# Five convolution taps made on ScalarE, two weight blocks split, and five waits moved, in a two-block transformer kernel

**Profile.** One profiled execution on the slowest core, in us unless ns is written; L12 is line 12 of the kernel. 1 busy time (PEld: TensorE's weight loads), 2 busy tenths in 40 slices (PEclk: granted clock), 3 DMA queues, 4 the chain that ended last, 5 costly groups with the idle time before them and its releaser, 6 DMA issues.

```text
span 1244.4 us, 16137 instructions
## 1 busy us (share of the span) xinstructions
PE 1234.6 (99%) x6320; PEld 1047.8 (84%) x6320; DVE 804.5 (65%) x1208; ACT 654.4 (53%) x987; POOL 31.5 (3%) x36
## 2 busy tenths in 40 slices
PE   9999999999999999999999999999999999999997
PEld 8888888888888888899978887888888888888886
DVE  5655556868757555578999765655557675755455
ACT  7545546668574444464536646544445654644442
POOL 0000000010000000000001000000001000000000
PEclk9999999999999999999999999999999999999999
DMA  9755555552355555544344634655554443565540
GB/s 366 275 186 181 190 181 192 164 193 85 111 176 182 191 191 189 186 158 181 105 169 167 214 111 174 202 189 190 189 190 152 170 153 119 194 229 186 187 169 34
DMA packets 60747, 219.95 MB, mean 177 GB/s; under 512 B 6657, under 2 KB 7937, under 8 KB 60033
## 3 DMA queue, kind: packets, MB, share of 16 engines
q1 hardware_dynamic: 60528, 218.68, 51.4%
q10 hardware_dynamic: 144, 0.26, 0.1%
HBM read 217.86 MB, written 1.05 MB: 176 GB/s over the span
## 4 chain that ended last, share of the span: by engine, by line
PE 95%; DVE 3%; ACT 2%; issue 0%; DMA 0%; POOL 0%; DVEq 0%; ACTq 0%
PE bank L1991 26%; PE bank L1993 26%; PE bank L1992 26%; PE bank L2043 2%; PE bank L2013 2%; PE bank L2242 2%; PE bank L2044 1%; PE bank L2391 1%; PE bank L2352 1%; PE bank L2212 1%; DVE w_lo L1175 1%; PE bank L2363 1%; DVE arena L1832 1%; PE bank L2024 1%; PE bank L2384 0%; ACT xs L795 0%
## 5 line engine op out<-in xcount | busy, mean ns | idle before, releaser
L1175 DVE TENSOR_TENSOR w_lo<-w_raw,w_hi 128x1024 fp32r<-128x1024 f32 x385 | 472.5, 1231 | 346.6 <-ACT w_hi L633 345.4
L633 ACT ACTIVATE w_hi<-w_raw 128x1024 fp32r<-128x1024 f32 x385 | 406.2, 1058 | 429.1 <-PE bank L1993 406.1
L1991 PE MATMUL bank<-w_hi,x_hl 128*128 128x512 f32 (+2 forms) x908 | 356.2, 392 | 0.3 <-DVE w_lo L1175 0.3
L1993 PE MATMUL bank<-w_hi,x_hl 128*128 128x512 f32 (+2 forms) x908 | 351.5, 387 | 0.0
L1992 PE MATMUL bank<-w_lo,x_hl 128*128 128x512 f32 (+2 forms) x908 | 351.2, 387 | 0.0
L1993 PEld LDWEIGHTS bank<-w_hi,x_hl 128*128 128x128 f32 x908 | 170.5, 188 | 34.5
L1991 PEld LDWEIGHTS bank<-w_hi,x_hl 128*128 128x128 f32 x908 | 170.6, 188 | 33.9 <-issue 0.5
L1992 PEld LDWEIGHTS bank<-w_lo,x_hl 128*128 128x128 f32 x908 | 170.7, 188 | 33.0
L1991 PE MATMUL bank<-w_hi,h_hi 128*128 128x512 f32 (+1 forms) x364 | 142.0, 390 | 0.0
L1993 PE MATMUL bank<-w_hi,h_lo 128*128 128x512 f32 (+1 forms) x364 | 141.3, 388 | 0.0
L1992 PE MATMUL bank<-w_lo,h_hi 128*128 128x512 f32 (+1 forms) x364 | 141.2, 388 | 0.0
(11 more groups left out here) (322 smaller groups left out, 1379.9 us busy)
## 6 DMA issues: line engine op xcount, KB each, us to landing
w_raw<-weights_d SPq DMA_DIRECT2D x394, 512.0 KB, 3.3
arena<-ln_rows_d SPq DMA_DIRECT2D x3, 1024.0 KB, 5.4
arena<-weights_d SPq DMA_DIRECT2D x4, 512.0 KB, 4.7
arena<-late_d SPq DMA_DIRECT2D x1, 1056.0 KB, 6.4
arena<-first_d SPq DMA_DIRECT2D x2, 512.0 KB, 5.5
xs<-x_d SPq DMA_DIRECT2D x2, 512.0 KB, 7.4
kv_mem<-mem_d SPq DMA_DIRECT2D x1, 1024.0 KB, 11.6
out_d<-kv_mem SPq DMA_DIRECT2D x4, 256.0 KB, 2.0
```

What stands on the lines that cost most here:

```text
L633: nc.scalar.activation(w_hi[:, slot(b), :], w_raw[:, b % RAW, :], ACT.Copy).then_inc(hi_ready, 1)
L1175: nc.vector.tensor_tensor(w_lo[:, slot(b), :], w_raw[:, b % RAW, :], w_hi[:, slot(b), :].bitcast(F32), ALU.subtract).then_inc(lo_ready, 1)
L1991: nc.tensor.matmul(out, wh, xh, start=start, stop=False, skip_group_check=True)
L1993: return nc.tensor.matmul(out, wl, xh, start=False, stop=stop, skip_group_check=True)
```

**Starting point.**

- median of 3 runs: 1246.39 us (1246.32 to 1246.51)
- the profiled execution's own time: 1246.24 us
- its span in the trace: 1244.4 us, granted clock 0.999
- PE (TensorE) busy: 1234.6 us, 99%
- DVE (VectorE) busy: 804.5 us, 65%
- ACT (ScalarE) busy: 654.4 us, 53%
- chain that ended last: PE 95%, DVE 3%, ACT 2%

**Task.**

```python
h = x @ w_in
q, f_pre, i_v, g, a, a_gate = jnp.split(h, [...], axis=-1)
...
o = hgrn2_chunked(heads(q), heads(k), heads(i_v), heads(log_f))
...
u = a * jax.nn.sigmoid(a_gate)
u = lax.conv_general_dilated(u, cv_w, window_strides=(1,), padding=[(CV_K - 1, 0)],
    dimension_numbers=('NWC', 'WIO', 'NWC'), feature_group_count=CV_CH) + cv_b
u = jax.nn.silu(layer_norm(u, cv_ln_g, cv_ln_b))
y = jnp.concatenate([o, u], axis=-1) @ w_out
...
for l in range(2):
    y = hybrid_ab_mixer(x, ...) if l % 2 == 0 else multiscale_pool_mixer(x, ...)
    x = layer_norm(ALPHA * x + y, ln_mix_g[l], ln_mix_b[l])
    x = layer_norm(ALPHA * x + memory_cross_attention(x, mem_n, ...), ln_xa_g[l], ln_xa_b[l])
    x = layer_norm(ALPHA * x + swiglu_ffn(x, ...), ln_ffn_g[l], ln_ffn_b[l])
```

**Change tried.** Blocks 14 and 15 of the stream `ab_in` (two of the query's) leave `WHOLE` and are split like the others. Of the convolution's 31 taps the last five are now made by ScalarE as products of all four chunks, into two buffers in turn (`ag`, and the place of `hg`), and VectorE adds each set of four with one instruction; the other taps are placed anew. Five waits are moved: behind the convolution's last taps a block's split is put between them; the two halves of the second mixing norm (8) are normalised one right behind the other, with the split behind both; one split in the first attention comes two heads later; the first pair of chunks of the x that goes into the last two feed-forwards is rounded chunk by chunk; and the last quarter of the output is stored in two parts, the second by ScalarE's queue.

```diff
-WHOLE = [FIRST["ab_in"] + n for n in (0, 1, *range(10, 16), 20)]
+WHOLE = [FIRST["ab_in"] + n for n in (0, 1, *range(10, 14), 20)]
...
+        TAP_MADE = 5
+        tap_buf = [ag, flat(hg).rearrange("p (c s) -> p c s", s=S)]
...
-        XH_PART = ((0, 2), (2, 4), (4, 6), (6, 8))
+        XH_PART = ((0, 1), (1, 2), (2, 4), (4, 6), (6, 8))
...
         KV_FILL = (0, 1, 2, 3, 4, 9, 11)
+        KV_SPLIT = (1, 2, 3, 4, 7, 10, 12)
+        Y_PARTS = ((0, slice(0, HALF)), (0, slice(HALF, D)), (1, slice(0, HALF)), (1, slice(HALF, D - S)), (1, slice(D - S, D)))
...
@@ scalar: ln_x
-                    for k, (a, b) in enumerate(XH_PART):
-                        if v in (6, 9) and c == b - 1:
+                    for a, b in XH_PART:
+                        if v in (6, 9) and c % 2 and a // 2 == c // 2:
                             act.wait_ge(xn_ready, XN[v] + DC * t + b)
                             nc.scalar.activation(x_hi[:, a:b, s], xs[:, a:b, 0, s], ACT.Copy).then_inc(xh_ready, 1)
...
@@ scalar: first attention
-                if i - 1 in KV_FILL:
-                    m = KV_FREE + KV_FILL.index(i - 1)
+                if i in KV_SPLIT:
+                    m = KV_FREE + KV_SPLIT.index(i)
                     mem_blocks(0, m, m + 1)
...
@@ scalar: recurrent heads
+            def make_taps(j):
+
+                if j == 0:
+                    act.wait_ge(u_ready, CC)
+                if j >= 2:
+                    act.wait_ge(tap_added, j - 1)
+                k = CV_K - TAP_MADE + j
+                for c in range(CC):
+                    nc.scalar.activation(tap_buf[j % 2][:, c, :], ub[:, c, k:k + S], ACT.Copy, scale=col("cv_w", c * CV_K + k)
+                                         ).then_inc(tap_made, 1)
+
+            for j in range(3):
+                make_taps(j)
+
             for h in range(HG_HEADS):
                 if h == HG_HEADS - 2:
+                    act.wait_ge(tap_added, 4)
                     done(FIRST["ab_g"] + 3)
...
+                if h < 2:
+                    make_taps(3 + h)
                 if 0 < h < HG_HEADS - 1:
                     blk()
...
@@ scalar: second mixing norm
             ln_norm(8, 0)
-            blk()
             ln_norm(8, 1)
+            blk()
...
             token_ffn(3, FFN4)
+            t, w = Y_PARTS[4]
+            act.wait_ge(y_row, 5)
+            act.dma_start(out[:, t, w], y_rows[:, t, w]).then_inc(out_done, 16)
...
@@ vector
+            def add_taps(j):
+
+                dve.wait_ge(tap_made, CC * (j + 1))
+                settle()
+                nc.vector.tensor_tensor(flat(conv), flat(conv), flat(tap_buf[j % 2]), ALU.add).then_inc(tap_added, 1)
+                dve.wait_ge(tap_added, j + 1)
...
-            ahead = (0, 0, 2, 1, 3, 0, 0, 0, 0, 0, 0, 27, 8, 0, 1, 11, 0, 0, 4, 4)
+            ahead = (0, 0, 2, 1, 3, 0, 0, 0, 0, 0, 0, 21, 8, 0, 1, 11, 0, 0, 4, 4)
...
             masked_scores()
-            conv_taps(9)
+            conv_taps(6)
+            add_taps(0)
...
                 if h >= 2:
                     blk()
-                conv_taps((5, 5, 3, 1)[h])
+                for j in ((1,), (2, 3), (4,), ())[h]:
+                    add_taps(j)
+                conv_taps((2, 0, 0, 1)[h])
...
+            conv_taps(4)
+            blk()
             conv_taps(CC * CV_K)
-            blk()
             blk()
...
-            mark(ln_part(8, 0, 0))
-            ln_stats(8, 0)
+            for t in range(2):
+                mark(ln_part(8, 0, t))
+                ln_stats(8, t)
             ln_norm(8, 0)
-            blk()
-            mark(ln_part(8, 0, 1))
-            ln_stats(8, 1)
             ln_norm(8, 1)
+            blk()
             blk()
```

More of the change, by code:

```diff
@@ L407, in build @@
         row_in, y_set = sems("row_in y_set")
+        tap_made, tap_added = sems("tap_made tap_added")
         LN = {v: k for k, v in enumerate((5, 6, 7, 8, 9, 10))}
@@ L414, in build @@
         AHEAD_AT = {FIRST["xa_q0"] + 4: (0, FIRST["mem1c"]), FIRST["xa_q1"] + 4: (1, FIRST["mem1e"])}
-        FILL = {v: n for v, n in ((0, 0), (1, 8), (2, 16), (3, 24), (4, 32), (5, 40), (6, 44), (8, 52), (9, 56))}
-        XH = {v: 40 + n for v, n in ((5, 0), (6, 4), (8, 12), (9, 16))}
+        FILL = {v: n for v, n in ((0, 0), (1, 8), (2, 16), (3, 24), (4, 32), (5, 40), (6, 44), (8, 54), (9, 58))}
+        XH = {v: 40 + n for v, n in ((5, 0), (6, 4), (8, 14), (9, 18))}
         XN = {5: 0, 6: 8, 7: 24, 8: 32, 9: 40}
-        XH_PART = ((0, 2), (2, 4), (4, 6), (6, 8))
+        XH_PART = ((0, 1), (1, 2), (2, 4), (4, 6), (6, 8))
+        NX = len(XH_PART)
+        X_PART = [k for k, (a, b) in enumerate(XH_PART) for _ in range(a, b)]
         LN_COL = {5: 0, 6: 16, 7: 32, 8: 8, 9: 24}
@@ L561, in _ @@
                 sp.dma_start(w_raw[:, b % RAW, :], w_d[b]).then_inc(raw_in[b % RAW], 16)
[L562 to L566, removed]
+            for n, (t, w) in enumerate(Y_PARTS[:4]):
+                sp.wait_ge(y_row, n + 1)
+                sp.dma_start(out[:, t, w], y_rows[:, t, w]).then_inc(out_done, 16)
+            sp.wait_ge(out_done, 16 * 5)
         @block.gpsimd
@@ L1143, in _ @@
             ln_norm(8, 0)
+            ln_norm(8, 1)
             blk()
-            ln_norm(8, 1)
             mem_blocks(1, 10, 14)
@@ L1465, in last_rows @@
                 dve.wait_ge(rooted, ROOT[10, t])
-                for h in range(2):
-                    w = slice(h * HALF, (h + 1) * HALF)
-                    dve.wait_ge(vec_chain, chain[0] - 1 + h)
+                for w in (w for part, w in Y_PARTS if part == t):
+                    dve.wait_ge(vec_chain, chain[0] - 1 + (w.start >= HALF))
                     nc.vector.scalar_tensor_tensor(y_rows[:, t, w], y_mid[:, t, w], ln_r[:, t:t + 1], ln_rows[:, 1, w],
@@ L1512, in ln_norm, with ln_lo @@
                                         ).then_inc(nd_ready, 1)
-            def ln_lo(v, t, lo=0, hi=4):
+            def ln_lo(v, t, lo=0, hi=NX):
                 s = slice(t * P, (t + 1) * P)
@@ L1517, in ln_lo @@
                     c = slice(*XH_PART[k])
-                    dve.wait_ge(xh_ready, XH[v] + 4 * t + k + 1)
+                    dve.wait_ge(xh_ready, XH[v] + NX * t + k + 1)
                     low(x_lo[:, c, s], xs[:, c, 0, s], x_hi[:, c, s], xl_ready)
@@ L1611, in memory_attention @@
                 ln_norm(v, 0)
-                ln_lo(v, 0, 0, 1)
+                ln_lo(v, 0, 0, 2)
                 ln_stats(v, 1)
-                ln_lo(v, 0, 1, 3)
+                ln_lo(v, 0, 2, 4)
                 ln_norm(v, 1)
-                ln_lo(v, 0, 3, 4)
+                ln_lo(v, 0, 4, NX)
                 blk()
@@ L1741, in _ @@
                     softmax_out(i - 1, HEADS[i - 1])
-                if i - 2 in KV_FILL and i < NH - 1:
+                if i - 1 in KV_SPLIT and i < NH - 1:
                     blk()
@@ L1756, in _ @@
                     blk()
-                if i == NH + 1 and i - 2 in KV_FILL:
+                if i == NH + 1 and i - 1 in KV_SPLIT:
                     blk()
@@ L1820, in conv_taps @@
             def conv_taps(n):
-                for _ in range(min(n, CC * CV_K - sum(taps))):
-                    c = [c for c in range(CC) if taps[c] < CV_K and sum(taps) >= comes[c]]
+                for _ in range(min(n, CC * (CV_K - TAP_MADE) - sum(taps))):
+                    c = [c for c in range(CC) if taps[c] < CV_K - TAP_MADE and sum(taps) >= comes[c]]
                     c = min(c, key=lambda i: (i == last[0], taps[i]))
@@ L1832, in conv_taps @@
                         ins = nc.vector.scalar_tensor_tensor(conv[:, c, :], src, w, conv[:, c, :], ALU.mult, ALU.add)
-                    if k < CV_K - 1:
+                    if k < CV_K - TAP_MADE - 1:
                         mark(ins)
@@ L2266, in token_ffn @@
                     token_turns(range(b0, b0 + 4), PB[0:2], [(2 * i, 2 * i + 1) for i in range(4)], x_hi, x_lo, True, True,
-                                ready=lambda c, t: pe.wait_ge(xl_ready, FILL[V_IN[f]] + 4 * t + c // 2 + 1),
+                                ready=lambda c, t: pe.wait_ge(xl_ready, FILL[V_IN[f]] + NX * t + X_PART[c] + 1),
                                 between=lambda: ln_turn(V_IN[f], 1), ahead=AHEAD)
```

**After the run.** Change in run time: +0.29%.

The changed kernel takes 1250.07 us (median of 8 runs, 1249.63 to 1250.20) against 1246.45 us of the kernel before (median of 8 runs, 1246.30 to 1246.92). The ratio is 1.0029, with a 95% interval of 1.0021 to 1.0038: 3.6 us slower, where 4.1 us faster was forecast. The profiled execution took 1250.14 us, its span is 1248.3 us.

What follows compares the result with a forecast made beforehand. TensorE was taken to set the time nearly everywhere, except around the convolution, where VectorE is saturated. Gains of 0.5 + 2.0 + 1.2 + 0.4 = 4.1 us gave 1242.3 us, between 1239.8 and 1246.0.

Steps and rivals of the forecast that it cites:

- the two new splits: On VectorE, around the convolution: two more weight splits cost 2.3 us, set against twenty taps less, 7.9 us.
- TensorE's 1.2 us for two blocks split instead of whole: On TensorE: splitting two whole blocks gives back 1.2 us, of which 0.5 us was counted.
- VectorE's balance: Twenty taps less (7.9 us) against five additions (5.7 us) and two splits (2.3 us): near nought, perhaps 0.5 us less.
- The 2.0 us for the new order of the last taps: Behind the convolution: four taps instead of nine precede the split TensorE waits for; five leave the path, 2.0 us.
- The second mixing norm: Last mixing norm: halves normalised without a weight split between, so TensorE's 1.6 us wait for ScalarE shrinks by 1.2 us.
- The three small moves: Finer first pair of x, smaller last store, later split in first attention: 0.4 us together, an estimate.
- The way to the other side: Head loop: additions wait for ScalarE's products, five handovers stall VectorE about 1.2 us each; 1248 us or so; slower 0.06.
- Products: On ScalarE: twenty products at about 0.42 us each, 8.4 us in a stretch where it mostly waits.

**Why the prediction was wrong.**

**The main cause: VectorE waited in order for rounded blocks, with taps that were ready standing behind.** The kernel was forecast to be 4.1 us faster and was 3.6 us slower (1246.45 to 1250.07 us). The forecast counted the two new splits as 2.3 us of work for VectorE and balanced them against the taps that were taken off. It did not ask when their operand would be there, so the wait ahead of them stood in its sum at nothing. In the changed kernel VectorE reaches the split of block 14 at 596.7 us, and ScalarE rounds that block only at 600.0 us, because its program puts the rounding behind sigmoids that wait for TensorE; the split of block 15 waits in the same way. VectorE idled 4.4 and 1.7 us, while 21 taps that needed nothing more stood behind. Moving 20 taps ahead of three splits, with the same instructions, brought the time from 1250.07 to 1244.52 us: the order is worth 5.5 us, and that is more than the whole loss of 3.6 us. Leaving the two blocks whole, with all else of the change kept, gave 1244.53 us, and splitting them in the kernel before, with nothing else changed, 1254.38 us.

The Trainium skill, "PSUM — Partial Sum Buffer", section "Engine vs sequencer instructions", says that the queues of ScalarE, VectorE and GpSimdE are strict FIFO. The traces agree: the taps ran during the wait only when the program put them ahead of it.

**Moving 15 of the taps, ahead of the two new splits only, was not enough**: 1247.91 us. The split blocks also take places in a ring of five, so a later block (19) could be rounded only when TensorE was done with block 14 instead of block 8, and VectorE waited 1.8 us there. In the profiled run of that kernel, the longest of ten (1250.03 us), TensorE then paused 2.5 us within the head loop, its granted clock was 0.57 and 0.58 in the two windows of 4 us from 644 us on, and VectorE waited for it in turn. With five taps more ahead of that split, the pause was 1.3 us, the clock stayed at 1.00 and the time fell by 3.4 us. How much of these 3.4 us is the clock and how much the wait was not separated.

**TensorE's 1.2 us for two blocks split instead of whole was right in size.** The transposes behind the scores come 1.2 us earlier, after allowing for an offset of 0.2 us. The forecast credited 0.5 us of it to the kernel, and that did not arrive: VectorE and not TensorE set the start of the heads. With the two blocks whole and the rest of the change kept the kernel takes 1244.53 us, and with them split and 20 taps moved ahead of the waits 1244.52 us.

**VectorE's balance was right.** Its busy time is 804.4 us, against 804.5 us before. An addition of 1,024 columns takes 1.23 us, and taking off 20 taps pays for five of those and two splits and no more. So making taps on ScalarE and splitting two blocks did not win here: with the five moved waits alone the kernel takes 1243.94 us, and with taps and splits added in the good order 1244.52 us, a difference that the intervals do not separate. With the taps on ScalarE and the blocks whole, VectorE still waited 2.4 us for one rounded block, and no run shows that kernel without this wait.

**The 2.0 us for the new order of the last taps did not exist.** The forecast said that five taps leave TensorE's path and that the convolution is needed some microseconds later. It had read the chain of waits as if VectorE alone held TensorE for 3.56 us. In fact TensorE was at work up to 672.46 us, and its wait was 0.27 us. The last thing that it did ahead of the product it waited for was to turn the convolution itself, from 671.41 us on, and by its end that takes in all nine taps: the convolution is needed 1.3 us earlier than the split, not later. With only this part undone the changed kernel takes 1249.64 us, against 1250.07 us, and not 2.0 us more.

**The second mixing norm was right in kind, and worth more**: TensorE's wait of 1.6 us is gone, and in the trace of the kernel with the five moved waits alone TensorE gains 1.8 us there, where 1.2 us were forecast. The three small moves, priced at 0.4 us by an estimate, gave 0.5 us (first attention), 0.4 us (rounding of x) and nothing (the last store). Together the five moves gave 2.4 us (1246.33 to 1243.94 us) of the 3.6 us forecast for them: what is missing is the order of the last taps, and the other four brought somewhat more than their price.

**The way to the other side was named in the wrong place.** The prediction feared that ScalarE's products would come late and stall VectorE at each of five handovers, for 1248 us. In the trace the handovers show no wait of VectorE: the first addition starts within 0.1 us of the taps ahead of it. Products took 0.41 us each, as forecast (eight in 3.30 us), in time in which ScalarE idled. What the loop lost was small and was work: with the two blocks whole, TensorE came to the heads 0.2 us earlier than before and to the fourth head 0.3 us later, as two additions (2.5 us) stood behind the second head's state where five taps (2.1 us) had stood. The stall of the changed kernel was of the feared kind, a VectorE that waits for ScalarE, but 40 us earlier and for weight blocks.

**What to carry to other kernels.**

For an instruction added to a saturated engine's queue, ask when its operand will be there, and not only how long it takes: look up in the trace where the producing engine's program has that step, and what it waits for ahead of it. Work that is ready belongs ahead of such a wait, and a block added to a ring of buffers also delays the later blocks that get its slot. A row of VectorE's instructions in a chain of waits is not yet a gain: here 3.56 us of taps ended in 0.27 us of idle TensorE. Read what TensorE did meanwhile before crediting the row.

**What was not expected of the hardware.**

A pause of TensorE can cost more than its length. Behind pauses of 4.0 us (changed kernel) and 2.5 us (15 taps moved, the longest of ten runs) the granted clock fell to 0.50, that is 1.2 GHz of 2.4 GHz, in part of the next 7 us (windows of 2 us show 0.50 at 642 to 646 us and at 646 to 650 us); a product of 512 columns then took 0.43 us from start to start instead of 0.23 us. In the first case this cost next to nothing, since VectorE was the later of the two (5.4 us late at both of the first two heads). In the second VectorE waited for TensorE at the next two heads, 1.6 and 1.0 us; how much of that is the clock and how much the pause itself was not separated. Behind a pause of 1.3 us (20 taps moved) the clock stayed at 1.00.
